# RWKV-7 recurrence: where the next head pair's key norms, bonus and reciprocals are computed

### Which function is being tuned?

```python
kk = heads(k * k_k)
kk = kk / jnp.maximum(jnp.linalg.norm(kk, axis=-1, keepdims=True), 1e-12)
k = k * (1 + (a - 1) * k_a)
...
def step(S, inp):
    r_t, d_t, k_t, v_t, kk_t, a_t = inp
    sk = jnp.einsum('bhvk,bhk->bhv', S, kk_t)
    S = (S * d_t[:, :, None, :] - sk[..., None] * (kk_t * a_t)[:, :, None, :]
         + v_t[..., None] * k_t[:, :, None, :])
    return S, jnp.einsum('bhvk,bhk->bhv', S, r_t)
...
y = ((y - mean) * lax.rsqrt(var + RW_GN_EPS)).reshape(b, t, d) * lnx_g + lnx_b
bonus = jnp.sum(r_h * k_h * r_k, axis=-1, keepdims=True) * v_h
y = (y + bonus.reshape(b, t, d)).astype(xn.dtype)
```

### What does the change do?

Three things of the next pair and one of the pair before change their places in the queues.

- The reciprocals of the key norms (`inverse_norms`) go from ahead of the mask of level 2 to behind it, and those of the deviations (`inverse_deviations`) from ahead of the mask of level 4 to behind it.
- The spread of the key norms on TensorE (`key_norms`) goes from level 2 to where the bonus product was, ahead of G; their multiplication on VectorE (`unit_keys`) from level 2 to behind `Ws`.
- The terms of the bonus (`bonus_terms`) go from level 1 to behind `normed`; the bonus product (`bonus`) from ahead of G to behind `sample_states`, and `bonuses`, which takes it out, to the end of the pair, behind `scale_k`.

```diff
             for l in range(1, 6):
                 PIPE += [(i, f"t{l}", 0), (i, f"z{l - 1}", 0), (i, f"t{l}", 1), (i, f"z{l - 1}", 1)]
-            PIPE += [(i - 1, "mean")] if l == 1 and prev else [(i + 1, "kn")] if l == 2 and ahead else []
+            PIPE += [(i - 1, "mean")] if l == 1 and prev else []
...
-        PIPE += ([(i + 1, "bonus")] if ahead else []) + [(i, "G"), (i, "H"), ..., (i, "RP"), (i, "yl")]
+        PIPE += ([(i + 1, "kn")] if ahead else []) + [(i, "G"), (i, "H"), ..., (i, "RP"), (i, "yl")]
+        PIPE += [(i + 1, "bonus")] if ahead else []
...
-        EVENTS = ("q0", "diff", "rkr", "inv", "ready")
+        EVENTS = ("q0", "diff", "inv", "rkr", "ready")
...
                 for l in range(1, 6):
-                    if l == 4 and i:
-                        inverse_deviations(i - 1)
                     level(i, l)
                     if l == 1 and i:
                         center(i - 1)
                     if l == 2 and ahead:
-                        unit_keys(ahead)
+                        inverse_norms(ahead)
+                    if l == 4 and i:
+                        inverse_deviations(i - 1)
                     if l < 5:
                         update(i, f"x{l}", Xc)
-                    if l == 1 and ahead:
-                        bonus_terms(ahead)
-                        inverse_norms(ahead)
                 if i:
                     normed(i - 1)
+                if ahead:
+                    bonus_terms(ahead)
                 update(i, "y5", Yc)
                 dve.wait_ge(small_ps, SUMS[i, "W"])
                 dve.tensor_tensor(Ws, BVc[:, SC, :], m.ps[:, 6, 0:HD], ALU.add).then_inc(sampw, 1)
+                if ahead:
+                    unit_keys(ahead)
                 if i:
                     finish(i - 1)
                 if ahead:
-                    bonuses(ahead)
                     scale_a(ahead)
...
                 if ahead:
                     scale_k(ahead)
+                    bonuses(ahead)
...
-                    if l == 2 and ahead:
-                        key_norms(ahead)
...
                 mm.then_inc(small_ps, 1)
                 if ahead:
-                    bonus(ahead)
+                    key_norms(ahead)
...
                 sample_states(i)
+                if ahead:
+                    bonus(ahead)
```

More of the change, by code:

```diff
@@ L1434, in rwkv_core @@
             PIPE += [(i, f"t{l}", 0), (i, f"z{l - 1}", 0), (i, f"t{l}", 1), (i, f"z{l - 1}", 1)]
-            PIPE += [(i - 1, "mean")] if l == 1 and prev else [(i + 1, "kn")] if l == 2 and ahead else []
+            PIPE += [(i - 1, "mean")] if l == 1 and prev else []
             PIPE += [(i, f"x{l}")] if l < 5 else []
         PIPE += ([(i - 1, "vn")] if prev else []) + [(i, "qt"), (i, "y5")]
-        PIPE += ([(i + 1, "bonus")] if ahead else []) + [(i, "G"), (i, "H"), (i, "g", 0), (i, "E"), (i, "N"), (i, "g", 1), (i, "RP"), (i, "yl")]
+        PIPE += ([(i + 1, "kn")] if ahead else []) + [(i, "G"), (i, "H"), (i, "g", 0), (i, "E"), (i, "N"), (i, "g", 1), (i, "RP"), (i, "yl")]
+        PIPE += [(i + 1, "bonus")] if ahead else []
     PIPE += [(LAST, "ys"), (LAST, "mean"), (LAST, "vn")]
@@ L1895, in _ @@
             keys(0)
+            inverse_norms(0)
             bonus_terms(0)
-            inverse_norms(0)
             unit_keys(0)
```

### What does the profiler show before the change?

One profiled execution on the slowest core, in us unless ns is written; L12 is line 12 of the kernel. 1 busy time (PEld: TensorE's weight loads), 2 busy tenths in 40 slices (PEclk: granted clock), 3 DMA queues, 4 the chain that ended last, 5 costly groups with the idle time before them and its releaser, 6 DMA issues. The chain is left out here.

```text
span 4035.8 us, 80753 instructions
## 1 busy us (share of the span) xinstructions
PE 3692.3 (91%) x35376; PEld 2868.5 (71%) x35376; DVE 2266.0 (56%) x3406; ACT 820.0 (20%) x1870; POOL 739.3 (18%) x504
## 2 busy tenths in 40 slices
PE   7999688788789999999997999999967999999997
PEld 4887566666646888877785777777744688887886
DVE  8441566666437666664545456565645666667253
ACT  6110334333212100010111222222222211111000
POOL 1221000000011222213342011010001222221343
PEclk9999899999989999999998999999988999999999
DMA  2221111010031111112221111111283111112222
GB/s 80 86 86 66 54 35 41 29 34 27 13 123 40 44 44 44 44 42 101 101 87 69 45 50 39 46 39 46 105 285 151 52 42 44 44 44 73 86 100 82
DMA packets 119014, 268.80 MB, mean 67 GB/s; under 512 B 38024, under 2 KB 59912, under 8 KB 116232
## 3 DMA queue, kind: packets, MB, share of 16 engines
q1 hardware_dynamic: 118664, 263.63, 18.8%
HBM read 214.64 MB, written 48.95 MB: 65 GB/s over the span
## 5 line engine op out<-in xcount | busy, mean ns | idle before, releaser
L367 PE MATMUL ps<-sb_h,sb_w 128*128 128x272 f32 x1672 | 408.1, 392 | 1.4 <-ACT sb_tmp L516 1.4
L367 PEld LDWEIGHTS ps<-sb_h,sb_w 128*128 128x128 f32 x1672 | 317.5, 190 | 67.7 <-issue 2.3
L367 PE MATMUL ps<-sb_x,sb_w 128*128 128x272 f32 x1216 | 291.1, 392 | 0.0
L367 PEld LDWEIGHTS ps<-sb_x,sb_w 128*128 128x128 f32 x1216 | 231.0, 190 | 47.6
L424 PE MATMUL ps<-sb_big,sb_w 128*128 128x272 f32 x1056 | 251.6, 396 | 2.5 <-issue 1.3
L424 PEld LDWEIGHTS ps<-sb_big,sb_w 128*128 128x128 f32 x1056 | 202.8, 192 | 46.8 <-issue 4.3
L719 DVE SCALAR_TENSOR_TENSOR sb_big<-sb_tmp,sb_big 128x1024 f32<-128x1024 f32 (+1 forms) x176 | 203.4, 1156 | 13.2
L2508 PE MATMUL ps<-sb_h,sb_w 128*128 128x384 f32 (+1 forms) x576 | 186.9, 468 | 0.0
L1403 PE MATMUL ps<-sb_x,sb_w 128*128 128x272 f32 x768 | 183.8, 392 | 0.0
L337 PE MATMUL ps<-sb_h,sb_w 128*128 128x384 f32 (+1 forms) x576 | 177.1, 469 | 3.9 <-DVE sb_tmp L694 2.1
L1403 PEld LDWEIGHTS ps<-sb_x,sb_w 128*128 128x128 f32 x768 | 145.9, 190 | 30.1
(11 more groups left out here) (394 smaller groups left out, 7091.6 us busy)
## 6 DMA issues: line engine op xcount, KB each, us to landing
sb_w<-wup SPq DMA_DIRECT2D x88, 512.0 KB, 4.1
sb_w<-wdown SPq DMA_DIRECT2D x48, 704.0 KB, 4.2
sb_w<-wqkv SPq DMA_DIRECT2D x36, 512.0 KB, 3.5
sb_w<-wrkv SPq DMA_DIRECT2D x24, 512.0 KB, 5.6
sb_tmp<-wdown SPq DMA_DIRECT2D x16, 704.0 KB, 4.1
sb_x<-kT SPq DMA_DIRECT2D x10, 1024.0 KB, 11.6
rkv_scratch<-sb_big SPq DMA_DIRECT2D x18, 544.0 KB, 6.5
sb_big<-vc SPq DMA_DIRECT2D x9, 1024.0 KB, 12.0
```

Source lines behind the costliest of these rows:

```text
L367: mm = pe.matmul(m.ps[:, 2 * HOME[f][p] + e, 0:PIECE], w, rhs[:, k, e * PIECE:(e + 1) * PIECE], start=(k == 0 and p not in ("P2", "P3")), ...
```

### What were the times without the change?

| | us |
|---|---|
| median of 3 executions (lowest, highest) | 4033.71 (4030.65, 4042.46) |
| the profiled execution's own time | 4037.63 |
| its span in the trace | 4035.8 |
| TensorE busy | 3692.3 (91%) |
| VectorE busy | 2266.0 (56%) |
| ScalarE busy | 820.0 (20%) |
| GpSimd busy | 739.3 (18%) |

### What was predicted before the run?

Neither engine was taken to bound the levels; TensorE-VectorE hand-overs, lengthened by queued work, did. Terms -3.9 - 0.5 - 1.6 + 2.1 gave -3.9 us a pair, -27 us over seven; less a few us, 4011 us, range 3998 to 4027.

### Faster or slower?

The kernel needs nearly the same time, 0.25% less.

The changed kernel took 4023.12 us (median of 15 executions, 4013.09 to 4032.51), the kernel before 4032.15 us beside it (15 executions, 4025.20 to 4042.46). The ratio is 0.9975, with a 95% interval of 0.9966 to 0.9984: about 10 us faster, between 6.5 and 13.7 us. The time lies inside the stated range of 3998 to 4027 us, but the gain is less than half of the 22.7 us that the forecast of 4011 us meant, and of the 27 us of its sum.

The account below looks back on a forecast made before the run.

Parts of the forecast that it names:

- 3.9 us: Level 2: gain a pair, the 4.3 us that leave the path less about 0.4 us of held-up update.
- perhaps 0.5 us: Level 4: gain a pair from the deviation reciprocals placed behind the mask, since the update then waits for them.
- Both leave this path, 4.3 us: Level 2: TensorE's 3.03 us idle until the mask and the 1.29 us key-norm spread both go.
- Holds up the update by about 0.4 us: Level 2: the reciprocal behind the mask covers TensorE's next products but delays the update by about 0.4 us.
- Ahead of G and E, 1.6 us a pair: Ahead of G, TensorE saves about 2.1 us; VectorE's queue then limits at E, so 1.6 us are counted.
- The late bonus, 2.1 us a pair at the end: Pair's end: the bonus product ahead of the next chunk products adds 2.1 us; its evacuation fits VectorE's wait.
- The strongest way to the other side: Late bonus delays next pair's at and kq products, pushing VectorE's masks: 4 us a pair, 4044 us; slower had chance 0.05.
- ScalarE's copies and further waits for PSUM banks should keep a few us: Discount on the summed gain of 27 us over seven pairs: these keep a few us of it.

### Why was the prediction wrong?

The forecast was 4011 us, from a sum of -3.9 us a pair for seven pairs; the kernel took 4023.12 us, about 10 us less than before. The step that failed is the gain counted for the levels (the five steps that invert the triangular matrix), "3.9 us" for level 2 and "perhaps 0.5 us" for level 4: together 4.4 us a pair, where the traces show 1.9 us. Level 2 itself came near its term, 3.3 us a pair. What failed is that this was taken as the gain of the whole stage: the levels behind it were put at nothing, and levels 3 and 4 became 1.3 us a pair longer.

**Main cause: in the levels, the time taken from waits for VectorE came back as other waits of TensorE, for more than half as waits for its own instructions.** TensorE's waits for the level masks fell there by 23.4 us over the seven pairs, but all its idle time only from 59.9 to 58.5 us; idle time in which it waited for no other engine rose by 13.6 us (21.2 to 34.8), waits for the updates and for ScalarE's copies by 8.7 us. That such idle time is supply: a stretch of matmuls without any wait, in the levels' order of blocks, ran exactly 128 in 2.09 us and then paused, one block in 3.62 us. And with the level's matmuls halved at the same columns, both kernels had almost no such idle time in the levels, level 2 gave the same 23 us, nothing came back in levels 3 and 4, and the change was worth 30.4 us in place of 10; in the levels it was worth 3.6 us a pair at equal clock.

The levels of one pair have about 1120 recorded matmuls, so 8.75 blocks and, as an estimate from that measured pace, 31.7 us. They took 37.7 us a pair before and 35.8 us after, and 29.7 us with the change and half the matmuls. So the pace alone does not set the 35.8 us; pauses and the remaining waits add up.

- **"Both leave this path, 4.3 us".** True of the waits: over the recurrence TensorE's idle ahead of products that the level masks release fell from 31.8 to 7.0 us. In the pair that was read, level 2 became 4.02 us shorter (9.44 to 5.42 us), against the 3.9 us counted, and this pair kept it. In the second pair level 2 became 2.99 us shorter (8.41 to 5.42 us), and level 3 became 3.28 us longer (5.48 to 8.76 us), with a pause of 2.93 us inside a product. By pair the levels gained 3.2, 0, 0.3, 3.3, 4.1, 1.2 and 1.4 us.
- **"Holds up the update by about 0.4 us".** The reciprocal behind the mask does this, and the term was too small: over the recurrence the idle that the updates ended rose from 4.7 to 9.4 us (0.7 us a pair), and with half the level instructions from 5.3 to 20.4 us (2.2 us a pair). The pauses hide most of this cost in the kernel as it stands.
- **"The deviation reciprocals give perhaps 0.5 us".** Level 4 gave nothing: over the seven pairs it took 39.6 us before and 40.7 us after. In the pair that was read it took 5.94 us before and 6.00 us after, with a pause of 1.35 us in it.
- **Ahead of G and E, 1.6 us a pair.** It came out at 2.1 us (14.9 us over seven pairs), and for the reason given: the shorter product, the wait of 1.33 us ahead of G that became one of 0.18 us, and E no longer waited for.
- **The late bonus, 2.1 us a pair at the end.** It came out at 1.9 us (13.3 us over seven). The evacuation fits into VectorE's wait, as forecast. The strongest way to the other side, that the bonus would push the next pair's chunk products by 4 us, did not happen.
- **"ScalarE's copies and further waits for PSUM banks should keep a few us".** The discount was a few us; TensorE's waits for ScalarE's copies of z rose from 3.0 to 7.7 us. The larger loss, issue idle from 51.3 to 63.7 us in the recurrence, was not in the argument, although the trace of before had 51.3 us of it, in pauses of up to 1.7 us, many in the middle of products.

Single data loads made pauses longer. The load of 544 KB that starts after level 2 overlapped the pause of 2.93 us in the second pair; without the seven later loads it was 1.84 us. Time won by this is not shown: TensorE's idle time in the levels was 58.7 us without the loads and 58.5 us with them.

The Trainium skill, "Runtime: NRT & Kernel Launch", section "Instruction fetch mechanics", says that an engine's instructions are refilled in blocks of 16 KiB, that is 256 instructions. By this the trace agrees: 128 matmuls with their 128 weight loads run between two pauses, and the instruction queue moved 0.26 MB in 16 packets. The same section holds that fetching is hidden because the sequencer issues more slowly than blocks arrive. Here the measurement decides otherwise: 128 matmuls were executed in 2.09 us and a block came every 3.62 us.

What stays open: TensorE's granted clock over the recurrence was 0.94 in the trace of before and 0.96 in that of after, so a part of the 13.4 us of the levels in the traces is clock and not the change. It does not make the whole gain: among executions with 0.972 over the whole kernel, the kernel before took 4031.98 and 4032.74 us and the changed one 4013.09 to 4026.92 us (five). How many of the waits came back by the supply and how many by the held-up updates and copies is known only as far as this: with the bonus terms and the key-norm reciprocals alone put back ahead of the level-2 mask, 19.1 us of waits returned and the kernel took about 8.5 us more, while in the levels issue idle fell by 5.6 us and the waits for updates and copies by 8.1 us.

### What carries over to other kernels?

Where TensorE runs many small matmuls, count instructions as well as columns: here a long unwaited stretch of them was supplied with one block of 256 instructions in about 3.6 us, and a wait removed near that pace can come back as a pause further on, in a step that the change does not touch. So measure the whole stage, and not the step alone. Before counting a removed wait as gained, look at whether the trace has issue pauses in the middle of unwaited groups, at regular numbers of instructions, and read several repetitions of the loop, as a pause falls in another place in each. Fewer, wider matmuls are then worth more than a better order: the edit that halved the level's instructions, by giving up half of their weights, took 35 us from the kernel before. And compare stages at the same granted clock, as two executions can differ in it.

### What did the runs show of the hardware?

- 64 by 64 float32 matmuls of 64 columns ran at 2.09 us for 128 when all four blocks of TensorE took turns, and at 3.8 us for 128 when only two did; in neither case was anything waited for inside the 128.
- TensorE's pauses come after 128 matmuls with their weight loads, lasted 1.4 to 1.9 us in a stretch without other traffic, and up to 3.06 us in the recurrence, where data loads ran beside them.
- Waits for other engines and such pauses stand in for each other: with 30.4 us of waits for the masks in the levels the idle put down to issue was 21.2 us, with 7.0 us of them it was 34.8 us, and TensorE's whole idle time there hardly changed (59.9 and 58.5 us).
